# Expert steps of a mixture-of-experts layer put into loops of four

## What was changed

The 60 steps that are written out ahead of the last four become loops of four steps where the runs given to `steps` say so: PE and DVE loop over n = 4 to 35 (8 rounds) and 44 to 59 (4 rounds), ACT over n = 4 to 59 (14 rounds), POOL over 8 to 59 (13 rounds). The rest stays written out. In a loop the semaphore targets are computed from the loop's count. VectorE's 16 list rounds lie in its first loop, in every second step from n = 4; MAX8 writes to T8, and a copy of eight columns whose place depends on the count brings the values to LL. The drain after MAX8 is moved to just ahead of MATCH_REPLACE8, and another follows the copy. `list_apart` stands in steps 36 and 39, before it was in 26 and 50.

```diff
--- before.py
+++ after.py
@@ -1964,7 +1964,7 @@
 
             def dve_hid(dve, n, i):
                 s = n % 2
-                dve.wait_ge(gate_at, n + 1)
+                dve.wait_ge(gate_at, i * 4 + n + 1)
                 dve.wait_ge(silu_done, i * 4 + n + 1)
                 nc.vector.scalar_tensor_tensor(out=HG[:, s, :], in0=SG[:, s, :], scalar=GS[:, n % 4:n % 4 + 1],
                                                in1=PS[:, s, 256:512], op0=ALU.mult, op1=ALU.mult).then_inc(hid_full, 1)
@@ -1987,14 +1987,15 @@
                     act.wait_ge(y_out[s], i * 32 + 16 * (n // 2))
                 nc.scalar.activation(YS[:, s, :], PS[:, 6:8, :].rearrange("p a b -> p (a b)"), ACT.Copy).then_inc(y_ready, 1)
 
-            def gate_column(pool, n):
+            def gate_column(pool, n, i):
                 s = n % 4
-                pool.wait_ge(xg_in[s], 16 * (n // 4 + 1))
+                pool.wait_ge(xg_in[s], i * 16 + 16 * (n // 4 + 1))
                 pool.sem_inc(passed_pool, 1)
                 if n >= 4:
-                    pool.wait_ge(hid_full, n - 3)
+                    pool.wait_ge(hid_full, i * 4 + n - 3)
                     pool.sem_inc(passed_pool, 1)
-                pool.tensor_copy(GS[:, s:s + 1], XG[:, s, D + n:D + n + 1]).then_inc(gate_at, 1)
+                at = slice(D + n, D + n + 1) if isinstance(i, int) else bass.ds(i * 4 + (D + n), 1)
+                pool.tensor_copy(GS[:, s:s + 1], XG[:, s, at]).then_inc(gate_at, 1)
 
             def gather(pool, n, i):
                 s = n % 4
@@ -2006,7 +2007,7 @@
                     pool.wait_ge(xt_ps, i * 4 + n - 3)
                     pool.sem_inc(passed_pool, 1)
                 if n >= 4:
-                    pool.wait_ge(gate_at, n - 3)
+                    pool.wait_ge(gate_at, i * 4 + n - 3)
                     pool.sem_inc(passed_pool, 1)
                 pool.wait_ge(idx_at, i * 4 + n + 1)
                 pool.sem_inc(passed_pool, 1)
@@ -2093,14 +2094,22 @@
                 nc.vector.tensor_tensor(wl[:, g % RING, :], eraw[:, ER_PLACE[g % ER], :],
                                         wh[:, g % RING, :].bitcast(F32), ALU.subtract).then_inc(ov["split"], 1)
 
-            LIST_ROUND = {4 + 3 * x: 2 * ROUNDS + x for x in range(2 * ROUNDS)}
-            LIST_APART = {n + 1: q // ROUNDS for n, q in LIST_ROUND.items() if q % ROUNDS == ROUNDS - 1}
+            LISTED = 1 + 2 * ROUNDS // 2
+            LIST_APART = {4 * LISTED: 2, 4 * LISTED + 3: 3}
             LIST_TURN = {1: 1, **{n + 2: r for n, r in LIST_APART.items()}}
 
-            def steps(eng, first_, step):
+            def steps(eng, first_, step, *runs):
 
                 first_()
-                for n in range(E - 4):
+                n = 0
+                for a, b in runs:
+                    for n in range(n, 4 * a):
+                        step(n, 0)
+                    with eng.Fori(a - 1, b - 1) as i:
+                        for x in range(4, 8):
+                            step(x, i, a)
+                    n = 4 * b
+                for n in range(n, E - 4):
                     step(n, 0)
                 eng.wait_ge(sem("blocks_dma"), 32)
                 more[eng.engine] = more_count(eng)
@@ -2117,7 +2126,7 @@
                             pe.wait_ge(bank_free[1], unit_x // 2 + 1)
                         pe_up(pe, 0, 0, c)
 
-                def step(n, i):
+                def step(n, i, run=0):
                     if n + 1 < E:
                         pe_up(pe, n + 1, i, 0)
                     pe_ht(pe, n, i)
@@ -2127,7 +2136,7 @@
                         pe_xt(pe, n + 2, i)
                     elif n + 2 == E:
                         more_xt(pe, 0)
-                    if n in LIST_TURN:
+                    if run == 0 and n in LIST_TURN:
                         list_turn(pe, LIST_TURN[n])
                     if n == 1:
                         more_sum(pe)
@@ -2136,7 +2145,7 @@
                         pe_up(pe, n + 1, i, 3)
                     pe_down(pe, n, i, 0)
                     pe_down(pe, n, i, 1)
-                steps(pe, prologue, step)
+                steps(pe, prologue, step, (1, LISTED), (LISTED + 2, E // 4 - 1))
 
             @stage("act")
             def _(act):
@@ -2176,7 +2185,7 @@
                             for c in range(2):
                                 more_high(act, 0, c)
                     act_y(act, n, i)
-                steps(act, prologue, step)
+                steps(act, prologue, step, (1, E // 4 - 1))
 
             @stage("dve")
             def _(dve):
@@ -2194,14 +2203,14 @@
                             dve_xt(dve, 1, 0)
                     dve_hid(dve, 0, 0)
 
-                def step(n, i):
+                def step(n, i, run=0):
                     at = i * 24
                     if n + 1 < E:
                         c0 = up_chunk(n + 1, 0)
                         split(c0 + 0 + AHEAD, at)
                     dve_ht(dve, n, i)
-                    if n in LIST_ROUND:
-                        list_top(dve, LIST_ROUND[n])
+                    if run == 1 and n % 2 == 0:
+                        nc.vector.max(T8[:, 0, :], LV[:])
                     if n + 1 < E:
                         split(c0 + 1 + AHEAD, at)
                         if n + 2 < E:
@@ -2210,13 +2219,16 @@
                             more_xl(dve, 0)
                         split(c0 + 2 + AHEAD, at)
                         split(c0 + 3 + AHEAD, at)
-                    if n in LIST_ROUND:
-                        list_strike(dve, LIST_ROUND[n])
-                    if n in LIST_APART:
+                    if run == 1 and n % 2 == 0:
+                        dve.drain()
+                        nc.vector.match_replace(LV[:], T8[:, 0, :], LV[:], 0.0)
+                        nc.vector.tensor_copy(LL[:, bass.ds(i * 16 + 4 * (n - 4), 8)], T8[:, 0, :])
+                        dve.drain()
+                    if run == 0 and n in LIST_APART:
                         list_apart(dve, LIST_APART[n])
-                    if n - 1 in LIST_TURN:
+                    if run == 0 and n - 1 in LIST_TURN:
                         list_places(dve, LIST_TURN[n - 1])
-                    if n == 2:
+                    if run == 0 and n == 2:
                         more_blocks_of(dve)
                     d0 = down_chunk(n, 0)
                     split(d0 + 0 + AHEAD, at)
@@ -2227,7 +2239,7 @@
                         with dve.If(more[dve.engine] > 0):
                             for c in range(2):
                                 more_low(dve, 0, c)
-                steps(dve, prologue, step)
+                steps(dve, prologue, step, (1, LISTED), (LISTED + 2, E // 4 - 1))
 
             @stage("pool")
             def _(pool):
@@ -2237,17 +2249,17 @@
                     pool.wait_ge(sem("h2_out"), 48)
                     for n in range(4):
                         gather(pool, n, 0)
-                    gate_column(pool, 0)
-
-                def step(n, i):
-                    if n == 4:
+                    gate_column(pool, 0, 0)
+
+                def step(n, i, run=0):
+                    if run == 0 and n == 4:
                         pool.wait_ge(sem("blocks"), 1)
                         pool.dma_start(blocks, TBI[:]).then_inc(sem("blocks_dma"), 16)
-                    if n == 6:
+                    if run == 0 and n == 6:
                         pool.wait_ge(sem("blocks_dma"), 16)
                         pool.dma_start(TB[0:1, :], blocks[0:68, :].rearrange("(o p) c -> o (p c)", o=1)).then_inc(sem("blocks_dma"), 16)
                     if n + 1 < E:
-                        gate_column(pool, n + 1)
+                        gate_column(pool, n + 1, i)
                     if n + 4 < E:
                         gather(pool, n + 4, i)
                     elif n + 2 < E:
@@ -2256,7 +2268,7 @@
                         p = n + 4 - E
                         more_gather(pool, p, pool.value_load(TB[0:1, 3 * p + 1:3 * p + 2], min_val=0, max_val=255))
                     scatter(pool, n, i)
-                steps(pool, prologue, step)
+                steps(pool, prologue, step, (2, E // 4 - 1))
 
             def more_blocks(eng, block_, group_end):
```

## The program it belongs to

```python
scores = jax.nn.sigmoid(t @ w_router)                 # 512 tokens x 64 experts
_, eidx = lax.top_k(scores + router_bias, 8)
g = jnp.take_along_axis(scores, eidx, axis=1)
g = g / jnp.sum(g, axis=-1, keepdims=True) * ROUTED_SCALE
...
def expert_block(args):                               # 128 rows of one expert
    e, toks, gs = args
    xb = t[toks]
    return swiglu(xb, w1[e], w3[e], w2[e]) * gs[:, None]
...
routed = jax.ops.segment_sum(out.reshape(rows, D), row_tok, num_segments=n_tok)
```

## The kernel as it stood

| what | value |
|---|---|
| median time | 2449.08 us |
| profiled execution | 2451.5 us, span 2449.7 us |
| PE / DVE / ACT busy, share of the span | 93% / 64% / 49% |
| expert steps | about 480 to 1100 us of the span |
| instructions in the profile | 30819 |
| instruction fetch queues | 126 packets, 1.60 MB |
| weight transfer eraw, 1024 KB, issue to landing | 7.7 us median |
| MAX8 / MATCH_REPLACE8 / its value load, one | 0.412 / 0.409 / 0.084 us |

### Its profile

One profiled execution on the slowest core, in us unless ns is written; L12 is line 12 of the kernel. 1 busy time (PEld: TensorE's weight loads), 2 busy tenths in 40 slices (PEclk: granted clock), 3 DMA queues, 4 the chain that ended last, 5 costly groups with the idle time before them and its releaser, 6 DMA issues.

```text
span 2449.7 us, 30819 instructions
## 1 busy us (share of the span) xinstructions
PE 2267.1 (93%) x10172; PEld 1762.6 (72%) x10172; DVE 1580.0 (64%) x2431; ACT 1197.0 (49%) x1766; POOL 240.7 (10%) x355
## 2 busy tenths in 40 slices
PE   6998999899999999992899899999899888999997
PEld 5776676678888888871666688887678556888875
DVE  7789656899999999987564633333452667333335
ACT  4432434588888888871334333333222764322322
POOL 0000000233333333330000000000020000000000
PEclk8999999999999999996899999999999999999999
DMA  8521133699999999977220132223222001322332
GB/s 321 195 95 61 52 129 138 237 350 393 378 385 399 386 386 381 369 296 309 71 69 10 60 105 100 94 96 102 86 86 97 25 20 67 103 94 96 102 103 78
DMA packets 97374, 424.04 MB, mean 173 GB/s; under 512 B 20305, under 2 KB 20561, under 8 KB 70496
## 3 DMA queue, kind: packets, MB, share of 16 engines
q1 hardware_dynamic: 77168, 386.86, 42.8%
q0 software_dynamic: 19648, 34.72, 3.8%
q10 hardware_dynamic: 432, 0.87, 0.1%
HBM read 421.81 MB, written 39.45 MB: 188 GB/s over the span
## 4 chain that ended last, share of the span: by engine, by line
PE 79%; DVE 11%; issue 3%; ACT 3%; DVEq 2%; DMA 2%; SPq 0%; POOLq 0%; ACTq 0%; POOL 0%
PE PS L289 23%; PE PS L290 22%; PE PS L291 22%; PE PS L647 3%; PE PS L1904 2%; PE PS L669 2%; DVE wl L196 1%; DVEq L1216 1%; PE PS L658 1%; DVE M L1213 1%; DMA ada_wa<-wada 1%; PE PS L1929 1%; DVE X L573 1%; DVE X L577 1%; ACT wh L191 1%
## 5 line engine op out<-in xcount | busy, mean ns | idle before, releaser
L196 DVE TENSOR_TENSOR wl<-raw,wh 128x1024 fp32r<-128x1024 f32 x239 | 292.6, 1225 | 391.7 <-ACT wh L191 385.4
L289 PE MATMUL PS<-HTh,wh 128*128 128x512 f32 x1248 | 504.0, 404 | 31.5 <-DVE HTl L599 19.3
L290 PE MATMUL PS<-HTl,wh 128*128 128x512 f32 x1248 | 491.2, 394 | 0.0
L291 PE MATMUL PS<-HTh,wl 128*128 128x512 f32 x1248 | 490.5, 393 | 0.0
L196 DVE TENSOR_TENSOR wl<-eraw,wh 128x1024 fp32r<-128x1024 f32 x384 | 459.1, 1223 | 22.3 <-ACT wh L191 18.5
L191 ACT ACTIVATE wh<-raw 128x1024 fp32r<-128x1024 f32 x239 | 251.8, 1056 | 397.1 <-PE PS L291 373.3
L191 ACT ACTIVATE wh<-eraw 128x1024 fp32r<-128x1024 f32 x384 | 396.1, 1055 | 17.4 <-PE PS L291 12.8
L289 PEld LDWEIGHTS PS<-HTh,wh 128*128 128x128 f32 x1248 | 237.6, 190 | 98.5 <-issue 36.7
L290 PEld LDWEIGHTS PS<-HTl,wh 128*128 128x128 f32 x1248 | 237.8, 191 | 51.3 <-issue 3.6
L291 PEld LDWEIGHTS PS<-HTh,wl 128*128 128x128 f32 x1248 | 237.3, 190 | 50.7
L289 PE MATMUL PS<-wh,XTh 128*128 128x512 f32 x536 | 224.4, 419 | 4.3 <-DVE XTl L1957 2.0
(11 more groups left out here) (407 smaller groups left out, 3382.6 us busy)
## 6 DMA issues: line engine op xcount, KB each, us to landing
eraw<-wstream SPq DMA_DIRECT2D x192, 1024.0 KB, 7.7
raw<-wstream SPq DMA_DIRECT2D x240, 512.0 KB, 3.3
YG<-expert_rows SPq DMA_DIRECT2D x16, 1024.0 KB, 15.3
ada_w<-wada SPq DMA_DIRECT2D x28, 512.0 KB, 5.3
eraw<-wexp SPq DMA_DIRECT2D x9, 1024.0 KB, 7.6
ada_wb<-wada SPq DMA_DIRECT2D x2, 2048.0 KB, 15.6
ada_g<-wada SPq DMA_DIRECT2D x2, 2048.0 KB, 10.5
X<-xT SPq DMA_DIRECT2D x4, 512.0 KB, 7.6
```

What stands on the lines that cost most here:

```text
L196: nc.vector.tensor_tensor(wl[:, ci % RING, :], src, wh[:, ci % RING, :].bitcast(F32), ALU.subtract).then_inc(split_done, 1)
L289: nc.tensor.matmul(o, lh, rh, start=start, stop=False)
L290: nc.tensor.matmul(o, lh, rl, start=False, stop=False)
L291: return nc.tensor.matmul(o, ll, rh, start=False, stop=stop)
```

## A guess before measuring

TensorE was taken to bound the 64 expert steps. The sum was 2449 + 2 (list rounds) + 3.6 (jumps) + 11 (code fetched again) = 2466 us, range 2449 to 2490.

## On the chip

About level: a run takes 0.29% more time than it did.

The changed kernel takes 2456.28 us (median of six runs, 2453.06 to 2461.37) where the kernel before takes 2449.32 us (six runs). The ratio is 1.0029, 95% interval 1.0016 to 1.0043: slower by 7.0 us. Timed again later, it took 2453.15 us (twelve runs) beside 2449.71 us: ratio 1.0018, interval 1.0008 to 1.0028, 3.4 us. The profiled execution took 2454.45 us, with a span of 2452.7 us, 3.0 us above that of the kernel before, whose profile is of an execution of 2451.5 us, itself 2.2 us above its median.

A forecast was written before the change was run, and what follows sets the result against it.

The forecast's parts named there:

- the jumps: Expert loops' jumps back, priced from the up-projection loop at 0.30 us once per loop round; TensorE's 12 rounds: 3.6 us.
- the fetching of code: At 10 jumps back of TensorE's or VectorE's program, code fetched again at 1 to 3 us a time; 11 us.
- The bound: In the 64 expert steps TensorE has no gap to close; the change can only keep this pace or disturb it.
- VectorE's list rounds: In the expert steps, a 0.90 us round plus copy and waits barely fits every second step; 2 us more allowed.

## Looking back

### Why the prediction was wrong in its size

Main cause: in the looped code a list round delays VectorE's HG, for which TensorE waits, by about 0.2 us more, in each of 16 rounds. With VectorE alone written out again, and the other engines' loops and the denser rounds kept, the 32 steps that hold the rounds went from 309.13 back to 306.16 us. The whole time is too coarse for this: in the same session the medians were 2453.15 and 2452.24 us.

That the change came out slower was forecast, but mostly by luck: 14.6 of the 16.6 us that the prediction added came from two terms, the jumps and the fetching of code, of which the runs show 0.45 us at most.

- **The bound, right.** TensorE was said to set the pace with no gap to win. It kept the free step of 9.51 us; nothing became faster that was not list work moved elsewhere.
- **VectorE's list rounds, right in kind, sized at 2 us.** It was said that rounds in every second step still fit, and 2 us were allowed for them with the added copy and waits. Denser rounds written out lose 0.115 us each, as the rounds of every third step did (28.64 us for three steps, against 28.53 free). Looped, a round costs 0.19 us more, 3.0 us in all. Two things make 0.16 us of it: the copy (without it these steps were 0.08 us shorter), and a wait with a computed target behind a drain. From the start of the operation ahead of the drain to that of the next wl it takes 0.57 us in the loop and 0.49 written out, behind MATCH_REPLACE8 with the copy left out as well as behind MAX8 with the drain put back there. The other 0.3 us of the 3.0 were gone when TensorE, ScalarE and GpSimd were written out and VectorE alone looped (308.83 us). In the last loop, which holds no list round and so no drain, looping VectorE costs nothing: 152.23 us, and 152.22 with VectorE written out. The chain shows a 0.04 us register instruction in that gap; elsewhere such instructions run while VectorE is busy, and behind a drain it has nothing to do. That this instruction is what fills the 0.08 us is inferred from the chain; that the loop's form costs it is shown.
- **The jumps at 0.30 us, 3.6 us in all: wrong.** The figure was read from the alternation of 10.73 and 11.03 us in the up-projection loop. That goes on unchanged, but the last expert loop of four rounds takes 152.23 us with TensorE looped, 152.21 written out and 152.16 at the free pace. There a jump of TensorE costs nothing that can be seen, and in the list loop, at most 0.06 us a loop round, shared with ScalarE and GpSimd (309.13 or 309.28 us looped, 308.83 with these three written out). The 0.30 us was never shown to be the jump's.
- **Fetching code again, 11 us: wrong, and the largest miss.** It was put at 1 to 3 us for each of 10 jumps, should code have to be fetched again, because the bodies are long and the DMA engines full; the condition was then taken as met, and 11 us went into the sum. From 570 to 820 us the instruction queues moved 20 packets before and none in the changed kernel. The trace before already had a loop with no fetch, the up projection from 1475 to 1635 us. The Trainium skill, "Runtime: NRT & Kernel Launch", section "Instruction fetch mechanics", says that a taken branch whose target is not in the window held has to wait for a fetch, and gives the instruction memory as 2048 instructions for TensorE and 512 for most engines. The trace agrees as far as it goes: no packet moved, and no jump cost more than the 0.06 us above. A body of four steps is 4 x 46 weight loads and as many matmuls on TensorE, 368 beside its waits. The condition could have been held against that count before a price was put on it.
- **What was left out.** The prediction gave no term to the list work that was moved. Both list_apart and list_places pairs now lie in steps 36 to 43, and step 39 holds one of each (10.79 us). That stretch is 1.9 us longer and the last 16 steps are 1.3 us shorter, 0.6 us in these 24 steps. The 32 steps ahead of them gained 0.5 us by it (306.65 before, 306.16 with the work moved and VectorE written out), so over all 56 steps from 4 to 59 the move cost 0.15 us (536.81 against 536.66). Two steps of the kernel before took 10.09 and 10.08 us where its other steps with a list round took 9.73, for a reason that the trace does not show; without them the move would have cost about 0.9 us, by estimate. With the two parts of step 39 parted by one step, the stretch was 0.44 us shorter.

Sum in the profile: 2.5 in the list loop + 1.9 in the steps behind it - 1.3 in the last 16 = 3.1 us, as the spans differ by 3.0. The second timing has 3.4 us. That the spans agree so well is partly chance: outside these steps the changed kernel took 1912.9 and 1911.5 us in its two profiles, its variants 1908.1 to 1912.9, and the kernel before 1913.0. Why the first six executions of the changed kernel came out 7.0 us above stays open: no profile shows a loss outside the expert steps, though the one profile of the kernel before is of an execution 2.2 us above its median.

### What to carry to other kernels

Before a loop is charged for its jumps, look whether the instruction queues move anything while an existing loop runs, and count the body's instructions: here the jumps of TensorE under full DMA load cost at most 0.06 us each. What a loop did cost here lay on VectorE, the engine that TensorE waits for: a wait with a computed target took 0.08 us more behind a drain, probably for the instruction that computes it, and a place that depends on the count brought a copy for 0.08 us. A drain was cheaper here where no such wait followed at once: ahead of MATCH_REPLACE8 it cost 0.04 us a round less than behind MAX8. Two one-off delays ahead of the same wait cost more than the same two apart, by 0.44 us here.

### What the runs showed of the hardware

Loops, of 368 weight loads and matmuls a round on TensorE, ran on four engines for 250 us without one instruction packet, while written-out code fetched 16 KB packets on one queue (10 packets, 0.16 MB) and 8 KB packets on the other (10, 0.08 MB). Whether these fetches slow the steps is not shown: written out or looped, TensorE takes the last 16 steps without list work in 152.21 and 152.23 us, while two steps of the kernel before lost 0.36 us each behind MAX8 with no cause in the trace, which no step did in the run with VectorE alone written out.

Expert steps repeat to 0.03 us between two profiles of the changed kernel, but the granted TensorE clock in code that no run changed does not. From 220 to 235 us, in the first attention part, ahead of all changed code and with TensorE busy for over 14 of 15 us, the kernel before was granted 0.89 and the changed one 0.66, a mix of the levels of 1.2 and 2.4 GHz; profiled again, the changed kernel was granted 0.82 there (TensorE busy for 13.54 us). Kernel before:

```profile
220.00:235.00 15.00, 14.24 (x56) 9.72 (x57) 13.55 (x41) 6.72 (x21) 0.00 (x0) 0.89 0.17 64
1910.00:2017.00 107.00, 86.58 (x441) 55.73 (x441) 75.78 (x243) 82.60 (x239) 0.00 (x0) 0.90 0.02 8
```

Changed kernel:

```profile
220.00:235.00 15.00, 14.33 (x44) 9.71 (x45) 11.52 (x37) 4.99 (x18) 0.00 (x0) 0.66 0.16 58
1916.00:2023.00 107.00, 84.92 (x458) 55.26 (x457) 78.09 (x246) 82.58 (x239) 0.00 (x0) 0.97 0.04 15
```

In the later attention part it is the other way round, 0.97 against 0.90. Step 4 began at 512.76 us in the first profile of the changed kernel and at 511.43 in the second, which is the 1.3 us by which their spans differ. Such swings may be behind the spread of executions of one kernel; no run tells that for certain. A change of 3 us is read better from the steps than from the whole time.
